# The first modulation of a trunk layer in four rounds of a quarter of the features

### Which function is being tuned?

```
def rms_norm(x, gain):
    xf = x.astype(jnp.float32)
    y = xf * lax.rsqrt(jnp.mean(xf * xf, axis=-1, keepdims=True) + EPS)
    return (y * gain.astype(jnp.float32)).astype(x.dtype)

def swiglu(h, w_in, w_out):
    g, u = jnp.split(h @ w_in, 2, axis=-1)
    return (jax.nn.silu(g) * u) @ w_out
...
    mod = (jax.nn.silu(cond) @ w_mod + b_mod)[:, None, :]
    sh1, sc1, g1, sh2, sc2, g2, sh3, sc3, g3 = jnp.split(mod, N_MOD, axis=-1)
    h = rms_norm(x, norm_pre[0]) * (1.0 + sc1) + sh1
    x = x + 0.5 * g1 * rms_norm(swiglu(h, ffn_w_in[0], ffn_w_out[0]), norm_post[0])
```

### What does the change do?

The first modulation works in four rounds instead of two. Each round has a slab of 256 columns of the shift and one of 256 columns of the scale (1 MB each) and gives the vectors of two feature blocks. The sums of odd rounds stand in the other half of the PSUM bank's columns than those of even ones. TensorE now takes block 0 of slabs 0 and 1 before the second round, block 1 of both and blocks 0 and 1 of the third slab after it, then blocks 2 and 3 of slabs 0 and 1, the third round, blocks 2 and 3 of the third slab around the fold, the fourth round, and then the rest. The load of the third FFN slab stands behind those of the second round, and 16 filler transposes stand where 30 stood. The diff, without the places where only the number of early slabs is renamed:

```diff
--- before.py
+++ after.py
@@ -61,7 +61,8 @@
 ]
 
 
-MOD_ROUNDS = ((0, 2), (1, 3))
+ROUNDS = 4
+MOD_FIRST = 2 * ROUNDS
 MOD_AFTER = [2, 3, 5, 7]
 EARLY_GATES = 3
 LAST = 3
@@ -221,11 +222,11 @@
     XH = place("XH", [P, KT, T], fp32, at=tile_at(0))
     rowsA = place("rowsA", [120, P], fp32, at=tile_at(8))
     rowsB = place("rowsB", [36, P], fp32, at=tile_at(8) + 512)
-    modrow = [place(f"modrow{r}", [P, 512], fp32, at=tile_at(8) + 1024 + 2048 * r) for r in range(2)]
+    modrow = [place(f"modrow{r}", [P, 256], fp32, at=tile_at(8) + 1024 + 1024 * r) for r in range(ROUNDS)]
     late_at = [tile_at(MOD_LATE_FREE), tile_at(FT + MOD_LATE_FREE)]
     early_at = late_at[0] + 16384 + 2 * 2048
-    modw = [place(f"modw{s}", [P, KT, 512], fp32, at=at)
-            for s, at in enumerate((h_at + KT * TB, early_at, early_at + 16384, early_at + 2 * 16384))]
+    modw = [place(f"modw{s}", [P, KT, 256], fp32, at=at + s % 2 * 8192) for s, at in enumerate(
+        at for at in (h_at + KT * TB, early_at, early_at + 16384, early_at + 2 * 16384) for _ in range(2))]
     modl = [place(f"modl{s}", [P, KT, 512], fp32, at=late_at[s]) for s in (0, 1)]
     modrowl = place("modrowl", [P, 512], fp32, at=late_at[0] + 16384)
     S2 = place("S2", [P, KT, 62], fp32, at=late_at[0] + 16384 + 2048)
@@ -405,8 +406,8 @@
 
         wm = w_mod[0].rearrange("(k p) n -> p k n", p=P)
         def load_early_mod(i):
-            n = MOD_ROUNDS[i // 2][i % 2]
-            sp.dma_start(modw[i][:, :, :], wm[:, :, n * 512:(n + 1) * 512]).then_inc(sem(f"modw_in{i}"), 16)
+            first_col = i % 2 * D + i // 2 * 256
+            sp.dma_start(modw[i][:, :, :], wm[:, :, first_col:first_col + 256]).then_inc(sem(f"modw_in{i}"), 16)
 
         def load(i, k0, kn, src):
 
@@ -458,17 +459,21 @@
 
         load_early_mod(0)
         load_early_mod(1)
-        for n in range(3):
-            load_in0(n)
+        load_in0(0)
+        load_in0(1)
         load_early_mod(2)
         load_early_mod(3)
+        load_in0(2)
+        for i in range(4, 7):
+            load_early_mod(i)
+        load_early_mod(7)
         load_in0(3)
         load_mod(0)
-        sp.wait_ge(sem("mod_mm"), MOD_EARLY)
+        sp.wait_ge(sem("mod_mm"), MOD_FIRST)
         load_mod(1)
         def next_mod(i):
 
-            sp.wait_ge(sem("mod_mm"), MOD_EARLY + (1 if i == 2 else i))
+            sp.wait_ge(sem("mod_mm"), MOD_FIRST + (1 if i == 2 else i))
             load_mod(i)
 
         for n in (4, 5, 6):
@@ -653,27 +658,28 @@
         transpose(PP[2][:, 1, 0:36], rowsB[:, :]).then_inc(sem("vec_T"), 1)
         pe.wait_ge(sem("ones_set"), 2)
 
-        def mod_slab(w, i, first=False):
+        def mod_slab(w, i, first=False, cols=slice(0, 512)):
 
 
             for k in range(KT):
                 q = k % 4
-                m = mm(PP[3][32 * q:32 * q + 32, 0, :], S2[:, k, 30 - 2 * i:62 - 2 * i], w[:, k, :],
+                m = mm(PP[3][32 * q:32 * q + 32, 0, cols], S2[:, k, 30 - 2 * i:62 - 2 * i], w[:, k, :],
                        start=first and k < 4, stop=k >= 4, skip_group_check=not first)
             m.then_inc(sem("mod_mm"), 1)
 
         def early_mod(i):
             pe.wait_ge(sem(f"modw_in{i}"), 16)
             pe.wait_ge(sem("silu_c"), 2)
-            if i == 2:
-                pe.wait_ge(sem("modrow"), 1)
-            mod_slab(modw[i], i % 2, i % 2 == 0)
-
-        def fold_mod(i, rows):
+            r = i // 2
+            if r > 1:
+                pe.wait_ge(sem("modrow"), r - 1)
+            mod_slab(modw[i], i % 2, i % 2 == 0, slice(r % 2 * 256, r % 2 * 256 + 256))
+
+        def fold_mod(i, rows, first_at):
 
             pe.wait_ge(sem("modrow"), i + 1)
-            for q in range(4):
-                at = i * P + q * 32
+            for q in range(rows.shape[1] // P):
+                at = first_at + q * 32
                 m = mm(PP[3][:, 1, at:at + 32], rows[:, q * P:(q + 1) * P], ident[:, P:P + 32],
                        start=True, stop=True)
             m.then_inc(sem("mod_fold"), 1)
@@ -701,9 +707,9 @@
             first_tile(t)
         early_mod(0)
         early_mod(1)
-        fold_mod(0, modrow[0])
+        fold_mod(0, modrow[0], 0)
         pe.wait_ge(sem("x0_feat"), NCH)
-        keep_busy(30, PP[2][:, 1, 0:P])
+        keep_busy(16, PP[2][:, 1, 0:P])
 
 
         def to_features(b, t):
...
@@ -885,16 +891,31 @@
             if n in MOD_AFTER:
                 late_mod(MOD_AFTER.index(n))
 
-        for k in range(KT // 2):
+        first_slab(0, (0,))
+        first_slab(1, (0,))
+        early_mod(2)
+        early_mod(3)
+        first_slab(0, (1,))
+        fold_mod(1, modrow[1], 64)
+        first_slab(1, (1,))
+        first_slab(2, (0, 1))
+        for k in (2, 3):
             first_slab(0, (k,))
             first_slab(1, (k,))
-        early_mod(2)
-        early_mod(3)
-        first_slab(2, (0,))
-        fold_mod(1, modrow[1])
-        first_slab(2, (1, 2, 3))
-        for n in range(3):
-            first_slab(n, range(KT // 2, KT))
+        early_mod(4)
+        early_mod(5)
+        first_slab(2, (2,))
+        fold_mod(2, modrow[2], 128)
+        first_slab(2, (3,))
+        early_mod(6)
+        early_mod(7)
+        first_slab(0, (4,))
+        fold_mod(3, modrow[3], 192)
+        first_slab(0, (5,))
+        first_slab(1, (4, 5))
+        first_slab(0, (6, 7))
+        first_slab(1, (6, 7))
+        first_slab(2, range(KT // 2, KT))
         late_mods(2)
         for j in range(1, EARLY_PAIRS):
             if j == 1:
...
@@ -1241,25 +1262,32 @@
         act.wait_ge(sem("lb_max"), 1)
         A(LB[:, 1:3, :], LB[:, 1:3, :], ACT.Exp).then_inc(sem("lb_exp"), 1)
 
-        def mod_rows(slabs, rows):
+        def mod_rows(slabs, rows, cols):
             act.wait_ge(sem("mod_mm"), slabs)
-            A(rows[:, :], PP[3][:, 0, :], ACT.Copy).then_inc(sem("modrow"), 1)
+            A(rows[:, :], PP[3][:, 0, cols], ACT.Copy).then_inc(sem("modrow"), 1)
+
+        def first_rows(r):
+            mod_rows(2 * r + 2, modrow[r], slice(r % 2 * 256, r % 2 * 256 + 256))
 
         def first_hi(k):
             act.wait_ge(sem("h0_32"), k + 1)
             A(Hhi[:, k, :], HL32[:, k, :], ACT.Copy).then_inc(sem("h0_hi"), 1)
 
         next_hi()
-        mod_rows(2, modrow[0])
         next_hi()
+        first_rows(0)
         first_hi(0)
         first_hi(1)
         next_hi()
+        first_rows(1)
         first_hi(2)
         first_hi(3)
-        mod_rows(MOD_EARLY, modrow[1])
-        for k in range(KT // 2, KT):
-            first_hi(k)
+        first_rows(2)
+        first_hi(4)
+        first_hi(5)
+        first_rows(3)
+        first_hi(6)
+        first_hi(7)
         next_hi()
 
 
...
@@ -1757,11 +1785,22 @@
                                     MV[:, k, cnd:cnd + 1], ALU.mult, ALU.add)
             m.then_inc(sem("h0_32"), 1)
 
+        def first_vectors(r):
+
+            def groups(ap):
+                step = ap.ap[1][0]
+                return bass.AP(ap.tensor, ap.offset, [ap.ap[0], [KT * step, 2], [step, 2]])
+
+            span = slice(2 * r, 2 * KT)
+            for cnd in range(2):
+                sums = PP[3][:, 1, 64 * r:64 * r + 64].rearrange("p (q i c) -> p i q c", q=2, c=2)
+                link(V.tensor_tensor(groups(MV[:, span, cnd]), sums[:, 0:2, :, cnd], groups(VA[:, span]), ALU.add))
+
         dve.wait_ge(sem("x0_feat"), NCH)
-        for r in range(2):
+        for r in range(ROUNDS):
             dve.wait_ge(sem("mod_fold"), r + 1)
-            mod_vectors(r * P, MOD_ROUNDS[r])
-            ks = range(r * KT // 2, (r + 1) * KT // 2)
+            first_vectors(r)
+            ks = range(2 * r, 2 * r + 2)
             gains(0, True, False, ks[0], ks[-1] + 1)
             first_affine(ks[0])
             for k in ks:
...
```

More of the change, by code:

```diff
@@ L879, in late_mod @@
             if i == 0:
-                pe.wait_ge(sem("modrow"), 2)
+                pe.wait_ge(sem("modrow"), ROUNDS)
             mod_slab(modl[int(i == 1)], i, i == 0)
@@ L919, in _ @@
             if p == last_mod + 1:
-                fold_mod(2, modrowl)
+                fold_mod(ROUNDS, modrowl, 2 * P)
             if p == last_mod + 3:
@@ L1410, in late_rows @@
             if p == last_mod + 1:
-                mod_rows(MOD_EARLY + MOD_LATE, modrowl)
+                mod_rows(MOD_FIRST + MOD_LATE, modrowl, slice(0, 512))
             if p == last_mod + 4:
@@ L1968, in late_vectors @@
         def late_vectors():
-            dve.wait_ge(sem("mod_fold"), 3)
+            dve.wait_ge(sem("mod_fold"), ROUNDS + 1)
             mod_vectors(2 * P, range(MOD_EARLY, MOD_EARLY + MOD_LATE))
```

### What does the profiler show before the change?

The page is one execution under the profiler, slowest core; times in us unless marked ns, Lnnn a source line. Parts: engine busy times, 40 slices in busy tenths (PEclk is TensorE's granted clock), DMA queues, the critical chain, the costliest instruction groups (busy, mean ns, idle before and its releaser), DMA issues.

```text
span 1401.9 us, 23454 instructions
## 1 busy us (share of the span) xinstructions
PE 1380.4 (98%) x9561; PEld 1261.6 (90%) x9561; DVE 722.6 (52%) x1086; ACT 578.3 (41%) x933; POOL 716.1 (51%) x528
## 2 busy tenths in 40 slices
PE   6999999999999999999999999999999999999998
PEld 5799898999888888999999999988999999988886
DVE  5726565766712431478776312235567666676033
ACT  5233333444534663244445222257243443355243
POOL 1465545465865672324223433542466655668653
PEclk9999999999999999999999999999999999999999
DMA  9756676233535651212112222333122223334465
GB/s 347 258 156 221 216 234 210 61 92 90 173 127 166 194 174 49 61 54 62 53 41 65 76 76 76 106 105 105 32 75 84 81 78 91 91 104 153 135 195 181
DMA packets 215294, 173.34 MB, mean 124 GB/s; under 512 B 6472, under 2 KB 175636, under 8 KB 215060
## 3 DMA queue, kind: packets, MB, share of 16 engines
q1 hardware_dynamic: 212448, 170.61, 39.1%
q10 hardware_dynamic: 2740, 1.24, 0.3%
HBM read 168.65 MB, written 3.17 MB: 123 GB/s over the span
## 4 chain that ended last, share of the span: by engine, by line
PE 91%; DVE 2%; ACT 2%; DMA 1%; issue 1%; POOL 1%; SPq 1%; ACTq 0%; DVEq 0%; POOLq 0%
PE PP L805 31%; PE PP L603 27%; PE PP L622 9%; PE PP L624 9%; PE PP L623 9%; PE PP L661 2%; DMA W_in<-in_ffn_w_in 1%; PE PP L869 1%; PE PP L995 1%; PE PP L647 1%; POOL W_lo L536 1%; PE PP L1011 1%; DVE XTOK L1796 0%; ACT W_hi L1203 0%; ACT YB L1280 0%
## 5 line engine op out<-in xcount | busy, mean ns | idle before, releaser
L536 POOL TENSOR_TENSOR W_lo<-W_in,W_hi 128x512 fp32r<-128x512 f32 (+1 forms) x308 | 386.3, 1280 | 448.2 <-ACT W_hi L1203 440.8
L545 POOL TENSOR_TENSOR W_lo<-W_in,W_hi 128x512 fp32r<-128x512 f32 x108 | 169.6, 1584 | 190.4 <-ACT S_hi L1430 186.3
L1203 ACT ACTIVATE W_hi<-W_in 128x1024 fp32r<-128x1024 f32 x145 | 153.0, 1056 | 220.6 <-PE PP L624 116.3
L622 PE MATMUL PP<-W_hi,Mlo 128*128 128x512 f32 x440 | 172.5, 392 | 2.3 <-POOL W_lo L536 1.9
L624 PE MATMUL PP<-W_hi,Mhi 128*128 128x512 f32 x440 | 171.3, 389 | 0.0
L623 PE MATMUL PP<-W_lo,Mlo 128*128 128x512 f32 x440 | 171.3, 389 | 0.0
L603 PE MATMUL PP<-Hhi,W_hi 128*128 128x320 f32 (+2 forms) x640 | 154.1, 316 | 0.0
L603 PE MATMUL PP<-Hlo,W_hi 128*128 128x320 f32 (+2 forms) x640 | 149.6, 309 | 0.0
L603 PE MATMUL PP<-Hhi,W_lo 128*128 128x320 f32 (+2 forms) x640 | 149.6, 309 | 0.0
L805 PE MATMUL PP<-Hhi,W_hi 128*128 128x320 f32 x432 | 134.9, 312 | 0.5 <-DVE TT L1989 0.5
L805 PE MATMUL PP<-Hhi,W_lo 128*128 128x320 f32 x432 | 133.5, 309 | 0.0
(11 more groups left out here) (280 smaller groups left out, 2966.3 us busy)
## 6 DMA issues: line engine op xcount, KB each, us to landing
W_in<-in_ffn_w_out SPq DMA_DIRECT2D x176, 256.0 KB, 3.3
W_in<-in_ffn_w_in SPq DMA_DIRECT2D x83, 512.0 KB, 4.5
modl<-in_w_mod SPq DMA_DIRECT2D x14, 2048.0 KB, 8.1
W_in<-in_w_in SPq DMA_DIRECT2D x32, 512.0 KB, 3.8
modw<-in_w_mod SPq DMA_DIRECT2D x4, 2048.0 KB, 14.1
HL<-g_rows SPq DMA_DIRECT2D x6, 512.0 KB, 6.2
V_in<-in_w_in SPq DMA_DIRECT2D x10, 256.0 KB, 4.1
O_in<-in_w_out SPq DMA_DIRECT2D x10, 256.0 KB, 6.2
```

The costliest lines, as they stand in the source:

```text
L536: return nc.gpsimd.tensor_tensor(lo[:, k0:k1, :], full[:, k0:k1, :], hi[:, k0:k1, :].bitcast(fp32), ALU.subtract)
L545: return nc.gpsimd.tensor_tensor(lo, full, hi.bitcast(fp32), ALU.subtract)
L622: mm(out, xh, wh, start=lead and kk == 0, stop=False)
L1203: A(W[i][0], W[i][2], ACT.Copy).then_inc(hi_done, 1)
```

### What were the times without the change?

| | before |
|---|---|
| median of 3 runs | 1403.21 us (1403.04 to 1404.62) |
| the profiled execution's own time | 1403.82 us |
| its span in the profile | 1401.9 us |
| TensorE busy | 1380.4 us (98%) |
| VectorE, ScalarE, GpSimd busy | 722.6, 578.3, 716.1 us |
| TensorE busy from 0 to 20.2 us | 10.69 us |
| TensorE busy from 20.2 to 29.1 us | 8.03 us |
| TensorE busy from 29.1 to 62 us | 31.35 us |
| TensorE busy from 62 to 200 us | 138.0 us |
| granted TensorE clock | 1.00 in each of these stretches |

### Did it help?

The kernel now needs 0.59% more time.

The changed kernel takes 1412.39 us (median of six runs), the kernel before 1404.01 us beside it: 8.4 us slower, ratio 1.0059 with a 95% interval of 1.0046 to 1.0072. The direction was forecast; the size was more than twice the 3.6 us of the sum, and outside the range.

What follows compares the result with a forecast made beforehand. TensorE, 98% busy, was taken as the bound: low part at 37.8 us, then 22.3 us of work and 1.3 of waits, ends the slabs at 61.4, 3.6 later; forecast 1407.0 us, between 1404.7 and 1409.0.

Steps and rivals of the forecast that it cites:

- the 3.6 us of the sum: First three slabs on TensorE: they were to end at 61.4 us, 3.6 us later than the 57.8 before.
- the earlier data helps little: First round: transposed features are complete only at 22.5 us and TensorE reaches the sums at 20.2, so earlier loads gain little.
- the first product starts at about 26.6 us: TensorE's first product after the first round: about 26.6 instead of 29.2 us.
- The sums shrank by 1.7 us: First round's sums on TensorE: forecast to shrink from 3.6 to 1.8 us with half the columns.
- Copy and fold: From the end of the first sums to VectorE's start: 1.9 us, forecast to shrink by about 0.8.
- GpSimd's wait makes TensorE run dry, for 4.7 us: Before the third slab: TensorE runs dry at 33.0 us, low part ready at 37.8, about 4.7 us idle.
- The terms given for the fourth block's readiness: Fourth feature block, awaited by GpSimd: ready at 36.5 us, from 32.2 + 3.4 + about 0.8, an estimate.
- the second round's fold ends at 32.1 us: TensorE's second fold: ends at 32.1 us, with 0.88 us for a block of a slab.
- 23.6 us pass from the third slab's low part to the end of the three slabs: From 37.8 to 61.4 us: 22.3 us of TensorE blocks, sums and folds, and some 1.3 us of waits.
- nothing later gives the delay back: After the three slabs: the delay stays, as TensorE was busy for all 138 us from 62 to 200 us.

### Why was the prediction wrong?

The main cause of the measured 8.4 us: GpSimd makes the low part of the third weight slab only when four feature blocks are ready, and the new order asks for it when two are. TensorE stands idle for 4.5 us, and its clock drops to half twice, once around this wait and once, earlier, behind the thin work around the first product. With GpSimd's wait cut to two blocks and nothing else the kernel took 1407.78 us, where the changed kernel took 1412.39. With the first filler long enough and fillers in the wait, so that only the low clock was gone, it took 1407.23 us (the kernel before took 1404.65 us beside these two and 1404.01 beside the changed kernel).

In the profiled executions the first three slabs end 8.3 us later than before (66.14 against 57.83 us), by these parts, which are differences between single executions:

| part | us | from |
|---|---|---|
| first product earlier | -3.4 | 25.75 against 29.17 us |
| half of the first sums now behind it, more waits for blocks | +3.5 | 32.18 us from first product to slabs' end with GpSimd's wait cut, 30 fillers and the second halves' low parts held back; 28.66 before |
| wait for the third slab's low part | +3.8 | 36.02 with fillers in both waits, which keep the clock up, less those 32.18 |
| low clock | +4.4 | 40.39 in the changed kernel, less 36.02 |

Of the low clock's 4.4 us, 2.5 go with the longer first filler alone (37.92 us from first product to slabs' end in place of 40.39) and 1.9 more with the fillers in the wait.

Step by step:

- That the earlier data helps little, and the first product starts at about 26.6 us: 25.75 us measured, near it, and in part by luck. The sums shrank by 1.7 us, as forecast. Copy and fold became 0.4 us shorter and not 0.8, because ScalarE made the high part of the second slab before it copied the sums, which had ended at 20.8 us (the copy began at 21.22). In return the sums began 1.3 us earlier, which the prediction did not have: the transposes at the very start took less time in this execution. In six profiles with the same TensorE work up to the sums these began between 18.49 and 20.21 us, so this part is not the change's.
- That GpSimd's wait makes TensorE run dry, for 4.7 us: right, 4.50 us measured. It was read from the program's wait and the rows of the kernel before. The terms given for the fourth block's readiness add up to 36.4 us and not 36.5, which changes nothing.
- That the second round's fold ends at 32.1 us, 5.5 us after the first product: this is where the prediction failed first and most. It ended at 34.8 us, 9.1 after the first product. The sums of the second round ran at half clock, 3.64 us instead of 1.93. The sum has no term for the shorter filler or for the clock: 16 transposes end 1.7 us ahead of the first product, and 0.9 us of work later comes another 0.66 us of wait. In the profiled executions neither alone lowered the clock. With 30 fillers the changed kernel kept 1.00 there, and the kernel before kept 1.00 with 16 fillers, as its work went on with hardly a pause.
- That 23.6 us pass from the third slab's low part to the end of the three slabs: wrong by the same error, 25.9 us measured (40.28 to 66.14). The wait was priced as idle time alone, and the work after it at the full clock. The work right behind it ran at a granted clock of 0.54 for 3.1 us, and up to the third round's sums took 7.0 us where 5.5 us pass when fillers keep the clock up.
- That nothing later gives the delay back: held. In the profiled executions the delay was 8.3 us at the slabs' end and 8.8 us at 482 us, where the kernel before makes a reciprocal that comes at 490.97 us in the changed one. That the medians differ by 8.4 us fits this; that it is the same to 0.1 us is chance, given how much the starts differ.

So the step that failed is the pricing of TensorE's work: all of it after the first product was taken at the full clock, and a wait as idle time and nothing else. The sum was short by 4.7 us: the low clock is 4.4 us of it, the smaller terms together 1.2, and the first product's earlier start takes 0.9 off.

The profile before gave 1.00 in every stretch of the first 200 us, and after its first product that kernel had no wait as long as 1 us in this stage, so it could not show what such a wait does. But it held a sign. Behind 9.5 us of idle time at the start, 24 filler transposes took 5.38 us, 0.22 us each, and 30 of the same kind took 3.47 us later, 0.12 us each.

The four rounds in themselves bring nothing. With the wait cut, 30 fillers and the second halves' low parts held back, the kernel is level with the one before, ratio 0.9993 (0.9984 to 1.0002). Its profiled execution starts 3.1 us earlier (26.06 against 29.17 us), of which 1.4 us is again an earlier start of the sums, and spends it. TensorE is busy for 29.56 us from the first product to the slabs' end, where before it was 27.18 us, because part of the first sums has moved behind that product; and waits come after each round instead of once.

### What carries over to other kernels?

When work is reordered on one engine, go through every wait on the engines that feed it. Here a pacing wait on GpSimd was left as it fitted the old order. Price a new wait of TensorE twice, as idle time and as the slow clock that may follow it; look at how dense the work behind a filler is before the filler is cut. Read the clock from the pace of equal instructions too, and not from the granted figure alone. When a wait is loosened, see what it kept apart: cutting GpSimd's sent its subtractions into VectorE's short instructions on the critical chain and gave 1.4 us back.

### What did the runs show of the hardware?

**A GpSimd instruction can hold up a small VectorE instruction, and sometimes a whole run of them does.** In the changed kernel with GpSimd's wait cut to two blocks and 30 fillers, a VectorE addition of two 128x1 SBUF columns (0.15 us in the median of its 15 uses) took 9.85 us while GpSimd subtracted slabs without a break; timelines of the two engines in that kernel:

```profile
507.65 2.54 POOL L541 TENSOR_TENSOR W_lo<-W_in,W_hi 128x512 fp32r<-128x512 f32 x2
...
515.15 2.53 POOL L541 TENSOR_TENSOR V_lo<-V_in,V_hi 128x512 fp32r<-128x512 f32 x2
```

```profile
507.85 9.85 DVE L1828 TENSOR_TENSOR ST<-ST 128x1 f32<-128x1 f32 x1
```

It ends with GpSimd's last, at 517.7 us, over eight GpSimd instructions of 1.27 us. That is not the rule. In the same execution each of the two instructions that make the second round's gain vectors (0.16 us each where nothing holds them up) waited for the end of one GpSimd instruction, 0.52 and 1.23 us, and the first of them got in while GpSimd's run went on. And in the kernel before the same addition and its twin got in each at the next end of a GpSimd instruction, while GpSimd's run went on:

```profile
504.81 1.10 DVE L1789 TENSOR_TENSOR ST<-ST 128x1 f32<-128x1 f32 x1
...
505.84 1.32 DVE L1789 TENSOR_TENSOR ST<-ST 128x1 f32<-128x1 f32 x1
```

The Trainium skill, page "SBUF — State Buffer", "Who interferes with whom", says that a VectorE instruction with two SBUF inputs contends with a GpSimd instruction that reads SBUF, and, of VectorE's two-port modes, that the one first issued gets the shared pair "for the whole instruction". The trace agrees on which instructions are hit: additions that read PSUM and one SBUF tile kept their 0.36 us a pair in the midst of the same GpSimd work. The gain vectors and the kernel before agree on how long, one instruction; the 9.85 us do not, and there the measurement decides: the wait can go on over several GpSimd instructions.

**Which of the two happens changes between executions.** In the changed kernel's profiled execution the first addition waited for GpSimd's whole run too, 9.82 us. So it did in the changed kernel with 30 fillers, alone and with GpSimd's wait cut; in the other five profiles, the kernel before among them, the pair of additions took 1.70 to 2.38 us. Where it waited long, TensorE then stood idle for 2.25 us. In the changed kernel's profiled execution the delay against the kernel before grew across this place from 8.8 us (at 482 us) to 12.8 (a reciprocal at 630.68 us before, 643.43 in the changed one), about the 4.1 us by which that execution lay above its kernel's median. It need not be the cause of that distance: the kernel with 30 fillers and the cut wait had the long wait as well, and its profiled execution lay at its median (1408.13 against 1407.92 us). What tips it one way or the other was not tested.

**The clock did not follow the length of one idle time alone, nor did it fall each time.** In the kernel before with 16 fillers 1.71 us of idle time and then dense work kept 1.00; in the changed kernel 1.70 us idle, 0.9 us of work and 0.66 us idle went with half clock for 6.8 us, and in the variant with only GpSimd's wait cut, whose TensorE work is the same up to there, for 3.4 us. Behind the 2.25 us of idle time just named the work is the same in three kernels, and windows from the restart on show the changed kernel, the one with 30 fillers, and the one with 30 fillers and the cut wait:

```profile
528.08:532.20 4.12, 4.12 (x15) 3.52 (x16) 1.43 (x5) 3.86 (x7) 2.51 (x2) 0.59 0.00 0
```

```profile
525.93:530.10 4.17, 4.17 (x17) 3.44 (x18) 1.43 (x5) 3.91 (x7) 2.53 (x2) 0.64 0.00 0
```

```profile
522.30:526.50 4.20, 4.20 (x23) 3.63 (x24) 1.43 (x5) 3.94 (x7) 2.56 (x2) 1.00 0.00 0
```

The clock fell in two of the three.

**The granted clock can read 1.00 while the work runs at half pace.** At the start of every profile here the transposes are slow at a granted clock of 1.00, 0.22 us each in the kernel before against 0.12 us later. How long this lasts differs between executions, 24 of them took 4.20 to 5.38 us, and it moves the start of the first sums with it.
